# A two-stage linear-attention turn on Trainium2: k's transposes in another PSUM bank, the loads of u asked for at other steps, and a new order of the steps

**Profiler page.** The page is one execution under the profiler, slowest core; times in us unless marked ns, Lnnn a source line. Parts: engine busy times, 40 slices in busy tenths (PEclk is TensorE's granted clock), DMA queues, the critical chain, the costliest instruction groups (busy, mean ns, idle before and its releaser), DMA issues. The chain is left out here.

```text
span 1585.0 us, 35026 instructions; the slowest of 8 cores (1541.4 to 1585.0 us)
## 1 busy us (share of the span) xinstructions
PE 1316.6 (83%) x14531; PEld 1148.4 (72%) x14531; DVE 807.7 (51%) x1482; ACT 575.3 (36%) x1352; POOL 278.7 (18%) x336
## 2 busy tenths in 40 slices
PE   3499999982678988888978988888985798889997
PEld 3489999982466776766767767666763577689996
DVE  3554233102445555556645545555665678465554
ACT  0265445213232333233323313223230587254442
POOL 2525220002222222122111101121021032100000
PEclk9999999975798999888989989899997899889999
DMA  7684533204334323344243333421435997155560
GB/s 202 166 252 147 192 129 117 98 18 119 131 126 123 122 84 107 122 126 126 73 150 111 113 126 126 135 78 72 151 123 131 244 205 188 67 186 192 182 210 29
DMA packets 164005, 213.87 MB, mean 135 GB/s; under 512 B 10172, under 2 KB 134102, under 8 KB 162166
## 3 DMA queue, kind: packets, MB, share of 16 engines
q1 hardware_dynamic: 163846, 211.63, 43.9%
HBM read 163.53 MB, written 48.07 MB: 134 GB/s over the span
## 5 line engine op out<-in xcount | busy, mean ns | idle before, releaser
L1192 PE MATMUL r_b<-f_whi,f_uth 128*128 128x512 f32 x288 | 141.1, 490 | 112.1 <-DMA f_utl<-scratch_ul 81.2
L451 PE MATMUL p_m<-p_uth,p_whi 128*128 128x256 f32 (+2 forms) x688 | 198.8, 289 | 13.8 <-DVE p_utl L557 12.0
L451 PE MATMUL p_m<-p_utl,p_whi 128*128 128x256 f32 (+2 forms) x688 | 197.7, 287 | 0.0
L451 PE MATMUL p_m<-p_uth,p_wlo 128*128 128x256 f32 (+2 forms) x688 | 197.4, 287 | 0.0
L1305 ACT COPY r_gt<-r_b 128x256 f32<-128x256 f32 x160 | 59.6, 372 | 331.5 <-PE r_b L1108 326.3
L1192 PEld LDWEIGHTS r_b<-f_whi,f_uth 128*128 128x128 f32 x288 | 63.0, 219 | 133.0 <-DMA f_utl<-scratch_ul 85.3
L1108 PEld LDWEIGHTS r_b<-r_tm,r_sc 64*64 64x64 f32 x2560 | 96.4, 155 | 72.1 <-DVE r_wm L1471 50.0
L1108 PE MATMUL r_b<-r_tm,r_sc 64*64 64x64 f32 x2560 | 109.2, 244 | 40.2 <-DVE r_wm L1471 40.1
L451 PEld LDWEIGHTS p_m<-p_uth,p_whi 128*128 128x128 f32 (+2 forms) x688 | 126.8, 184 | 16.3 <-DVE p_utl L557 12.1
L1193 PE MATMUL r_b<-f_wlo,f_uth 128*128 128x512 f32 x288 | 128.5, 446 | 0.0
L451 PEld LDWEIGHTS p_m<-p_uth,p_wlo 128*128 128x128 f32 (+2 forms) x688 | 126.9, 184 | 1.9
(11 more groups left out here) (316 smaller groups left out, 3169.2 us busy)
## 6 DMA issues: line engine op xcount, KB each, us to landing
m_raw<-in_w_mlp SPq DMA_DIRECT2D x32, 1024.0 KB, 6.3
f_uth<-scratch_uh SPq DMA_DIRECT2D x36, 512.0 KB, 8.1
f_utl<-scratch_ul SPq DMA_DIRECT2D x36, 512.0 KB, 9.1
r_adas<-in_w_ada SPq DMA_DIRECT2D x16, 1024.0 KB
scratch_prw<-p_stage SPq DMA_DIRECT2D x77, 128.0 KB, 2.1
p_xs<-in_x SPq DMA_DIRECT2D x8, 1024.0 KB, 6.8
scratch_uh<-p_uth SPq DMA_DIRECT2D x8, 1024.0 KB, 9.9
scratch_ul<-p_utl SPq DMA_DIRECT2D x8, 1024.0 KB, 11.7
```

Source lines behind the costliest of these rows:

```text
L451: mm = pe.matmul(out, w(wp, k), up[:, b, :, k, :], start=(k == 0 and a == 0), stop=(k == KT - 1 and a == 2), skip_group_check=True)
L1192: pe.matmul(fbk[:, :], uth[:, b, k, :], whi[:, k, :], start=(k == 0), stop=False)
```

**Timings so far.**

| | us |
|---|---|
| median of 3 runs | 1587.05 |
| lowest and highest | 1567.09, 1596.36 |
| profiled execution, its own time | 1586.77 |
| its span on core 0, the slowest | 1585.0 |
| spans of the 8 cores | 1541.4 to 1585.0 |
| TensorE matmuls busy | 1316.6 (83%) |
| VectorE busy | 807.7 (51%) |
| ScalarE busy | 575.3 (36%) |
| GpSimd busy | 278.7 (18%) |
| mean granted TensorE clock, by core | 0.902 to 0.930 |

**Task.**

```python
u = rmsnorm(h, norm1_g) * (1.0 + scale1) + shift1
p = u @ w_in                       # columns: RWKV-7, then q, k, v, og, f of FoX
p_rw, p_fx = p[..., :RW_COLS], p[..., RW_COLS:]
def step(S, inp):                  # RWKV-7, scanned over all tokens
    sa = jnp.einsum('bhvk,bhk->bhv', S, -kk_t)
    S = S * w_t + sa * (kk_t * a_t) + v_t * k_t
    return S, jnp.einsum('bhvk,bhk->bhv', S, r_t)
...
q, k, v, og, f = _split(p_fx, FX_SPLITS)
qh = to_heads(head_rmsnorm(q, q_norm_g)); kh = to_heads(head_rmsnorm(k, k_norm_g))
...                                # causal attention, 8 heads of 64, then
h = h + gate1 * (concat(y_rw, y_fx) @ w_o)
h = h + gate2 * (jnp.square(jax.nn.relu(u2 @ w_mlp1)) @ w_mlp2)
```

**Patch.** The change has three parts. The transposes of k and q (Ta, Tb) go into bank 2 in place of the projection's bank; so they wait for what used that bank (the norms `rn` in this turn), no longer for the unit to be evicted, and the step A3c, which also writes bank 2, waits for them. The first matmul of a unit no longer waits for the transposes. La and Lb, where SyncE asks for the next u, stand at the head of the turn and right behind p7, in place of behind w3 in the first half and near the end behind PL. And nearly all other steps of the turn stand in another order.

```diff
--- before.py
+++ after.py
@@ -742,17 +742,16 @@
 
 
 
-        TURN = [("S0", 1), ("A1a", 2), *side("za", "Ta"), ("A3c", 1), ("S1", 1), ("A3d", 1), *side("w0", "zb"), ("A1c", 2),
-                ("W2", 1), ("A3z", 1), ("X0", 0), *side("Nb", "w1", "zc", "ad0", "p0", "p1"), *inv("g0", "g1"), ("U0", 0),
-                *side("w2", "zd"), ("A1b", 2), *inv("t0", "t1"), ("D0", 0), *side("w3", "ze", "La"), ("A1t", 2),
-                *side("p2", "p3"), *inv("g2", "g3"), ("A1u", 2), ("X1", 0), *side("ad1", "zf"), *inv("t2", "t3"),
-                ("A2a", 2), ("A1d", 2), *side("p4", "p5", "zg"), *inv("g4", "g5"), ("U1", 0), ("A2s", 2), ("I0", 2),
-                ("A2m", 2), ("Yv", 0), *inv("t4", "t5"), ("D1", 0), ("Yu", 0), ("A2f", 2), ("A2g", 2), ("A2v", 2),
-                *side("p6", "p7"), *inv("g6", "g7"), ("A2k", 2), ("A2b", 2), *side("Ea", "ad2"),
-                ("OUT1", 0), *inv("t6", "t7"), ("A3a", 2), ("OUT2", 0), *side("Tb"),
-                *inv("g8", "g9"), ("A3e", 2), *side("Na", "p8", "p9", "p10"), ("A3f", 2), ("PL", 3), *inv("t8", "t9"),
-                *side("ad3", "AL", "Lb", "p11", "p12"), ("OUT3", 0), *side("p13", "p14", "p15", "Eb"),
-                *side(*(f"r{n}" for n in range(NROW)))]
+        TURN = [("S0", 1), ("A1a", 2), ("S1", 1), ("A3c", 1), ("A3d", 1), ("A1c", 2), ("W2", 1), ("X0", 0), ("A3z", 1),
+                *side("La", "za", "w0", "zb", "p0", "p1", "Nb", "ad0"), *inv("g0", "g1"), ("U0", 0), *side("w1", "zc"),
+                ("A1b", 2), ("A1t", 2), *inv("t0", "t1"), ("D0", 0), *side("w2", "zd"), ("A1u", 2), *side("p2", "p3"),
+                ("A1d", 2), *inv("g2", "g3"), ("A2m", 2), ("A2a", 2), *side("p4", "w3", "ze"), ("X1", 0), ("A2s", 2),
+                *inv("t2", "t3"), ("U1", 0), ("A2f", 2), *side("ad1", "zf"), ("I0", 2), *inv("g4", "g5"), ("A2k", 2),
+                ("A3a", 2), ("A3e", 2), *side("zg"), ("D1", 0), ("A2g", 2), *side("p5", "p6", "Ta"), *inv("t4", "t5"),
+                *side("p7", "Lb"), ("A2v", 2), ("Yv", 0), ("Yu", 0), *inv("g6", "g7"), *side("Ea"), ("A3f", 2), ("PL", 3),
+                ("A2b", 2), ("OUT1", 0), *side("p8", "p9"), *inv("t6", "t7"), *side("ad2", "Tb"), ("OUT2", 0),
+                *inv("g8", "g9"), *side("ad3", "AL", "p10", "p11", "p12"), *inv("t8", "t9"), *side("Na"), ("OUT3", 0),
+                *side("p13", "p14", "p15", "Eb"), *side(*(f"r{n}" for n in range(NROW)))]
 
         def run(front, back, beside):
 
@@ -1070,6 +1069,9 @@
                             pe.wait_ge(tr_ready.sem, tr_ready.this(i, 1))
                         else:
                             pe.wait_ge(feats_ready.sem, feats_ready.this(i, 1))
+                            turned_before = [norm[u] for u in (2 * i - 2, 2 * i - 1) if u in norm]
+                            if turned_before:
+                                pe.wait_ge(qt_taken, turned_before[-1] + 1)
                         for j in range(WT):
                             mm = pe.transpose(bk[2 + n][:, j * P:(j + 1) * P], f[("bt", "zt")[n]][:, j, :], ident[:, :])
                         mm.then_inc(tr_done.sem, 1)
@@ -1184,8 +1186,6 @@
                             pe.wait_ge(u_loaded[n % 2], 32 * (n // 2 + 1))
                             if n:
                                 pe.wait_ge(unit_taken, n)
-                            if n - 2 in norm:
-                                pe.wait_ge(qt_taken, norm[n - 2] + 1)
                         if n in phase_of and k % 2 == 0:
                             pe.wait_ge(fw_split, KT // 2 * x + k // 2 + 1)
                         b = n % 2
@@ -1200,9 +1200,12 @@
                             return
 
                         pe.wait_ge(qk_ready, norm[n] + 1)
-                        pe.wait_ge(unit_taken, n + 2)
+                        if j < NT:
+                            pe.wait_ge(rn_ready.sem, rn_ready.this(j, 1))
+                        if norm[n]:
+                            pe.wait_ge(qt_taken, norm[n])
                         for m in range(WT):
-                            mm = pe.transpose(fbk[:, m * P:(m + 1) * P], qk[:, n % 2, m * P:(m + 1) * P], ident[:, :])
+                            mm = pe.transpose(bk[2][:, m * P:(m + 1) * P], qk[:, n % 2, m * P:(m + 1) * P], ident[:, :])
                         mm.then_inc(qt_done, 1)
                     elif step == "zd" and j == 0:
 
@@ -1357,7 +1360,7 @@
                             return
                         act.wait_ge(qt_done, norm[n] + 1)
                         act.wait_ge(qk_stored, 32 * norm[n])
-                        act.copy(qkh[:, :], fbk[:, :]).then_inc(qkh_ready, 1)
+                        act.copy(qkh[:, :], bk[2][:, :]).then_inc(qkh_ready, 1)
                     elif step == "zb" and j == 0:
 
                         act.wait_ge(fabs_ready, 1)
@@ -1591,7 +1594,7 @@
                             return
                         dve.wait_ge(qkh_ready, norm[n] + 1)
                         dve.wait_ge(qk_stored, 32 * norm[n])
-                        tt(qkl[:, :], fbk[:, :], qkh[:, :].bitcast(F32), ALU.subtract).then_inc(qt_taken, 1)
+                        tt(qkl[:, :], bk[2][:, :], qkh[:, :].bitcast(F32), ALU.subtract).then_inc(qt_taken, 1)
                     elif step[:2] == "ad" and 0 < j <= NADA:
 
                         m = int(step[2])
```

**Outcome.** The kernel now needs 4.2% less time.

The changed kernel takes 1513.61 us (median of 10 runs, 1507.89 to 1521.18); beside it the kernel before takes 1581.28 us. The ratio is 0.958, with a 95% interval of 0.9544 to 0.9616: 4.2% faster. The time lies in the range, 2.6 us above the number. In some executions the cores of one die run at a lower granted clock and take longer; ratios with an interval leave these out, and where the traced execution was such a one, core 4 of the undisturbed die is read.

The account below looks back on a forecast made before the run. The prediction took TensorE's own queue to bound the mixing stage, some 820 us of 1587. It summed 1587 - 81 (wait for u) - 20 (clock) + 25 (new order) = 1511 us, range 1470 to 1552.

Parts of the forecast that it names:

- the range: Whole kernel: predicted time between 1470 and 1552 us; faster by over 2% was given 0.86.
- the number: Whole kernel: the single predicted time, 1511 us.
- TensorE's queue is the bound, and its wait for u, 81.2 us on core 0, goes.: Mixing stage: TensorE's queue bounds; its wait for the low half of u, 81.2 us in 17 waits, vanishes entirely.
- The other side that was named: Mixing stage: uncovered inverse and scan chain makes TensorE wait 5 us a turn; about 1575 us; within 2% had 0.11.
- The request was late because it stood behind PL: Turn shown: SyncE issues u's request at 602.97 behind PL, matmul starts 606.68; asking behind p7 removes 81.2 us.
- The clock gives 20 us more: Mixing stage: without idle time six matmuls a turn save 0.2 us each, 20 us in 17 turns.
- the 101 of the forecast: Mixing stage: the forecast's two savings, 81 us of wait for u and 20 us of clock.
- costs 25 us: Mixing stage: p8 behind g6 and g7 waits for ScalarE's copies and unit eviction, 1.5 us a turn, 25 us.
- The inverse's waits stay at 40.1 us: Mixing stage: TensorE's waits for the inverse's updates on VectorE stay 40.1 us; the filling steps are only dealt out anew.
- the sum: Whole kernel: 1587 - 81 - 20 + 25 = 1511 us.
- The other bank for the transposes of k and q is worth nothing by itself: Mixing stage: the bank change removes waits that hardly show, so it brings nothing by itself.

**Why the prediction held, and the step of it that failed.**

The kernel got 4.2% faster, 1513.61 us where 1511 was forecast. The main cause is one request for a transfer that goes out earlier. In the kernel before, u, the input of the projection, for the first unit of each turn was asked for behind a store of adaLN columns, which SyncE could not issue before VectorE had computed them, and a 1 MB load of `w_ada`. So the request went out 4.5 to 4.9 us behind the loads of the next tile (mean of 15 turns, by core), and TensorE's queue stood for u 54.6 to 81.2 us in all, by core. With the two entries of the list swapped and nothing else the request went out 0.05 us behind those loads, and the kernel took 0.9475 of the time before (0.9449 to 0.95); with only the two requests for u moved as the change moves them, 0.9471 (0.9378 to 0.9564).

- **TensorE's queue is the bound, and its wait for u, 81.2 us on core 0, goes.** Right. With only the requests moved the wait was gone and the wait for the inverse's update kept its 40.1 us. The other side that was named, a chain through VectorE and ScalarE that comes to light and takes the gain, did not show.
- **The request was late because it stood behind PL, the load of the next tile, and was issued at 602.97 us.** This step failed. The request at 602.97 is that for the turn's second unit, which is not waited for. The one that was waited for is issued at 595.03 and 595.69, and what stood in its way was the entry between PL and it: the store, for which SyncE waited 2.5 us in that turn, and the loads issued with it. With the request left behind PL but ahead of these, the wait fell to 8.8 to 14.1 us by core. The remedy worked all the same, because the new place, right behind p7, the last step of the turn's first unit, lies ahead of both.
- **The clock gives 20 us more.** Too small, and hidden by another error. With only the requests moved, TensorE's busy time in core 0's mixing stretch (from the first matmul on u to the first attention score), for the same matmuls, fell by 30 us, from 688.8 to 658.3, as the granted clock rose from 0.89 to 0.94. The forecast slowed six matmuls a turn; in the 4 us behind the wait shown, 14 ran at a clock of 0.50. The idle time fell by 71 us and not by 81, as other waits grew, among them 6.6 us for the transposes in the shared bank. So the stretch fell by 102 us, near the 101 of the forecast, from 836.9 to 734.9. Over the cores one us of wait cost 1.2 to 1.4 us of the stretch.
- **p8, the first step of a turn's second unit, right behind the inverse's steps g6 and g7 costs 25 us.** Right in place and size. The new waits, for the eviction of the unit before, are 20.4 us on core 0, and with p8 and p9 put behind the inverse's next steps, t6 and t7, the ratio went from 0.958 to 0.9426, 0.015 or about 24 us. The forecast took all of it for waiting; in the mixing stretch 14 of 25 us are TensorE's busy time at the lower clock.
- **The inverse's waits stay at 40.1 us.** Missed, by little: 29.7 us, 10.4 less. The wait for the split weights, which the sum did not have, grew by 17.5 us, so the two nearly cancel.
- **The other bank for the transposes of k and q is worth nothing by itself.** No gain showed: with the bank alone changed the kernel took 1596.46 us beside 1589.17, and part of the wait for u only moved to the next user of bank 2. What the bank allows is that a unit's transposes stand between two steps of another unit; with new order and new bank but old requests the ratio is 0.9972 (0.9914 to 1.003).

That the number came out within 3 us is in part luck. The sum starts from 1587 us, the median of 3 runs, and the kernel before takes 1581.28 us over 10; the forecast gain is 76 us, the measured one 68. The 81 us are those of the core that waited longest, and the others waited 55 to 70: by its ratio, moving the requests alone is worth 84 us of 1587 (69 to 99 by the interval), where the forecast had 101.

The change's large part, the new order of all steps, gave back a part of what the moved requests bring: 0.958 of the time before stands against 0.9471, two ratios whose intervals overlap, but the mixing stretch took 756.2 to 768.1 us on the eight cores in place of 734.0 to 736.8. With p8 and p9 moved it takes 734.3 to 738.6 us, so their place accounts for nearly all of it.

**What to carry to other kernels.**

When a compute queue waits for a transfer, read the issuing queue's list just ahead of that request before moving anything: what each entry there itself waits for, and how much it loads. An entry without haste that waits for another engine holds back every request behind it, and a swap of the two can be the whole remedy. Find the request by the buffer it fills and the time it lands, not by which request is nearest in time to the stall. And in a new order of many steps, check each first step of a group for what must have been emptied before it: two steps in the wrong place here cost a quarter of the gain.

**What the runs showed of the hardware.**

VectorE's busy time in the mixing stretch rose from 462.4 to 499.0 us in the new order, with the same instructions. The groups that grew most, before and then after (mean ns of one behind the busy time):

```profile
L1603 DVE SCALAR_TENSOR_TENSOR r_adac<-r_adas,silc,r_adac 128x256 f32<-128x256 f32 x112 | 54.2, 484 | 9.2
L1398 DVE TENSOR_TENSOR_SCAN r_lc<-folded,r_nlw 128x512 f32<-128x512 f32 x16 | 19.6, 1225 | 1.2
L1422 DVE SCALAR_TENSOR_TENSOR r_bt<-r_ta,r_kkr 128x512 f32<-128x512 f32 x16 | 12.3, 766 | 0.0
```

```profile
L1606 DVE SCALAR_TENSOR_TENSOR r_adac<-r_adas,silc,r_adac 128x256 f32<-128x256 f32 x112 | 72.7, 649 | 9.8 <-issue 0.9
L1401 DVE TENSOR_TENSOR_SCAN r_lc<-folded,r_nlw 128x512 f32<-128x512 f32 x16 | 30.1, 1879 | 1.2
L1425 DVE SCALAR_TENSOR_TENSOR r_bt<-r_ta,r_kkr 128x512 f32<-128x512 f32 x16 | 27.4, 1711 | 0.1
```

The three grew by 44.1 us together; one other group fell, the update of the scan's state (`r_state`), from 44.5 to 26.9 us. In the changed kernel the scan of the decays (`r_lc`) starts while a GpSimd instruction runs:

```profile
614.36 1.18 POOL L961 TENSOR_TENSOR r_smr<-folded,r_rn 128x512 f32<-128x512 f32 x1 [8.70 <-DVE r_rn L1409]
614.71 1.91 DVE L1401 TENSOR_TENSOR_SCAN r_lc<-folded,r_nlw 128x512 f32<-128x512 f32 x1
```

GpSimd's ends at 615.54; the scan's 1.91 us are 1.08 us beyond that, near the 1.23 us that it takes in the kernel before, where in that turn GpSimd starts only when the scan is done. The Trainium skill, SBUF — State Buffer, section SBUF: two separate sides, says that a VectorE instruction with two SBUF inputs and a GpSimd instruction that reads SBUF take a shared pair of ports in turn, for the whole instruction. The trace agrees nearly; no run here took the two apart. It cost no time that shows, since VectorE had room: the kernel with p8 and p9 put behind t6 and t7 kept these durations (1879 ns for the scan) and had the lowest ratio measured, 0.9426.
